# Stick-breaking scores as three passes over high and low parts, with one load of a logarithm and exponential table per block

### What does this kernel compute?

```python
def stick_breaking_attention(q, k, v):
    ...
    scale = D ** -0.5
    bounds = [(0, N_META)] + [(s, min(s + CHUNK, T)) for s in range(N_META, T, CHUNK)]
    for s0, s1 in bounds:
        z = jnp.einsum('bqhd,bkhd->bhqk', q[:, s0:s1].astype(f32), k[:, :s1].astype(f32)) * scale
        strict = jnp.arange(s1)[None, :] < jnp.arange(s0, s1)[:, None]
        log_1m = jnp.where(strict, jax.nn.log_sigmoid(-z), 0.0)
        after = lax.cumsum(log_1m, axis=3, reverse=True) - log_1m
        w = jnp.where(strict, jnp.exp(jax.nn.log_sigmoid(z) + after), 0.0)
        outs.append(jnp.einsum('bhqk,bkhd->bqhd', w, v[:, :s1].astype(f32)))
```

### What does the change do?

The scores become three passes in f32r over high and low parts of q and k, as in the projections. ScalarE makes the high parts (`heads_hi`, two copies of 128x528 per block), VectorE the low parts (`heads_lo`, two subtractions), and the exchange of partition halves moves from two f32 tensors (four transfers per block) to the four parts (twelve transfers per block, q's without the columns that are not read). ScalarE loads one table set by hand (`load_log_exp`) ahead of the first head's `soft` of a block, and the load of the exponential's table behind it goes; the logarithms are written over `spb`, `lbuf` goes. The small mask tile `never` is read from `never2`.

```diff
-            def turn_heads(i, b):
-                if isinstance(i, int) and i == 0:
-                    sp.wait_ge(zero_done, 1)
-                for c, src, dst in ((0, qs[b % 2], q_turned), (1, ks[b % 2], k_turned)):
-                    if isinstance(i, int):
-                        t = At(10, i, T_L1 + 5 * b + c)
-                        sp.wait_ge(pair_free[t.par], t.half + 1)
-                    for e in range(2):
-                        sp.dma_start(dst[HEAD * (1 - e):HEAD * (2 - e), :],
-                                     src[HEAD * e:HEAD * (e + 1), :]).then_inc(turned_in, 16)
+            def turn_heads(n):
+                sp.wait_ge(qklo_done, 2 * n + 2)
+                for e in range(2):
+                    to, own = slice(HEAD * (1 - e), HEAD * (2 - e)), slice(HEAD * e, HEAD * (e + 1))
+                    for src, dst in ((k_hi, kt_hi), (k_lo, kt_lo)):
+                        sp.dma_start(dst[to, :].bitcast(f32), src[own, :].bitcast(f32)).then_inc(turned_in, 16)
+                    for src, dst in ((q_hi, qt_hi), (q_lo, qt_lo)):
+                        sp.dma_start(dst[to, 0:N_META].bitcast(f32), src[own, 0:N_META].bitcast(f32)).then_inc(turned_in, 16)
+                        sp.dma_start(dst[to, N_META:].bitcast(f32), src[own, 256:T].bitcast(f32)).then_inc(turned_in, 16)
...
@@ def l1_pair(i):
-                        if c == 1 and not (isinstance(i, int) and b == 0):
+                        if c == 2 and not (isinstance(i, int) and b == 0):
                             wait_count(sp, z_done, 4 * i + 2 * b - 2)
-                            turn_heads(i, b - 1)
+                            turn_heads(2 * i + b - 1)
...
@@ def scores(n, b, e, behind=None):
                 if e == 0:
-                    pe.wait_ge(turned_in, 64 * (n + 1))
-                for k0, q0, w, bk, c0 in SB_PIECES:
-                    if e == 1 and c0 == 0:
-                        pe.wait_ge(wb_done, 3 * n + SB_ORDER.index(bk) + 1)
-                    at = HEAD * (e if bk < 2 else 1 - e)
-                    kk, qq = (ks[b], qs[b]) if bk < 2 else (k_turned, q_turned)
-                    pe.matmul(sp_[:, bk, c0:c0 + w], kk[at:at + HEAD, k0:k0 + P],
-                              qq[at:at + HEAD, q0:q0 + w], start=c0 == 0, stop=True, skip_group_check=True)
+                    pe.wait_ge(turned_in, 192 * (n + 1))
+                own, other = slice(HEAD * e, HEAD * (e + 1)), slice(HEAD * (1 - e), HEAD * (2 - e))
+                for p, (kk, qq, kt, qt) in enumerate(((k_hi, q_hi, kt_hi, qt_hi), (k_hi, q_lo, kt_hi, qt_lo),
+                                                      (k_lo, q_hi, kt_lo, qt_hi))):
+                    for k0, q0, w, bk, c0 in SB_PIECES:
+                        first = p == 0 and c0 == 0
+                        if e == 1 and first:
+                            pe.wait_ge(wb_done, 3 * n + SB_ORDER.index(bk) + 1)
+                        if bk < 2:
+                            keys, queries = kk[own, k0:k0 + P], qq[own, q0:q0 + w]
+                        else:
+                            at = 0 if q0 == 0 else N_META + q0 - 256
+                            keys, queries = kt[other, k0:k0 + P], qt[other, at:at + w]
+                        pe.matmul(sp_[:, bk, c0:c0 + w], keys, queries, start=first, stop=p == 2,
+                                  skip_group_check=True)
...
@@ ScalarE: def soft(n, e, between, behind=None):
-                    ins = act.activation(lbuf[:, at:at + w], sp_[:, b, 0:w], ACT.Abs)
+                    ins = act.activation(spb[:, at:at + w], sp_[:, b, 0:w], ACT.Abs)
                 ch.link(ins)
-                ch.link(act.activation(lbuf[:], lbuf[:], ACT.Exp, scale=-1.0))
+                ch.link(act.activation(spb[:], spb[:], ACT.Exp, scale=-1.0))
                 between()
                 for b, w, at in reversed(SB_BANKS):
-                    act.activation(lbuf[:, at:at + w], lbuf[:, at:at + w], ACT.Ln, bias=1.0).then_inc(l_done, 1)
+                    act.activation(spb[:, at:at + w], spb[:, at:at + w], ACT.Ln, bias=1.0).then_inc(l_done, 1)
...
+            def load_log_exp():
+                act.add_instruction(mybir.InstLoadActFuncSet(name=nc.get_next_instruction_name(),
+                                                             engine=mybir.EngineType.Activation,
+                                                             act_func_set_id=LOG_EXP_SET))
...
+            def heads_hi(i, b):
+                for c, (dst, src) in enumerate(((q_hi, qs), (k_hi, ks))):
+                    t = At(10, i, T_L1 + 5 * b + c)
+                    act.wait_ge(pair_free[t.par], t.half + 1)
+                    act.activation(dst[:], src[:], ACT.Copy).then_inc(qkhi_done, 1)
...
@@ ScalarE: def l1_block(i, b, out=0, following=6, turn=None):
+                load_log_exp()
                 soft(n, 0, between, behind)
-                load_exp()
                 weigh(n, 0)
                 split(4)
...
                 soft(n, 1, last)
+                if not out:
+                    heads_hi(i, b + 1)
                 split(following)
                 lru_root(n)
...
@@ VectorE: def l1_tile(i, b, c):
-                if c < 2:
-                    wait_count(ve, z_done, 2 * n - 2)
...
+            def heads_lo(n):
+                for c, (dst, src, hi) in enumerate(((q_lo, qs, q_hi), (k_lo, ks, k_hi))):
+                    ve.wait_ge(qkhi_done, 2 * n + c + 1)
+                    ve.tensor_tensor(dst[:], src[:], hi[:].bitcast(f32), ALU.subtract).then_inc(qklo_done, 1)
...
@@ VectorE: def l1_block(i, b, out=0, following=6, turn=None):
                 soft(n, 1)
+                if not out:
+                    heads_lo(n + 1)
                 split(following)
```

More of the change, by code:

```diff
@@ L62 @@
 LONG = 3
+LOG_EXP_SET = 6
 V_LAST = ((1, 400), (2, 448))
@@ L193, in build @@
         ident_b = sb("ident_b", [P, P], mybir.dt.bfloat16)
-        never = sb("never", [P, P], mybir.dt.bfloat16)
         never2 = sb("never2", [P, 448], mybir.dt.bfloat16)
@@ L248, in build @@
             with scope() as s3:
-                qs = [sb(f"qs{s}", [P, T], f32, s3) for s in range(2)]
-                ks = [sb(f"ks{s}", [P, T], f32, s3) for s in range(2)]
-                q_turned, k_turned = (sb(n, [P, T], f32, s3) for n in ("q_turned", "k_turned"))
+                qs, ks = (sb(n, [P, T], f32, s3) for n in ("qs", "ks"))
+                q_hi, q_lo, k_hi, k_lo = (sb(n, [P, T], f32r, s3) for n in ("q_hi", "q_lo", "k_hi", "k_lo"))
+                kt_hi, kt_lo = (sb(n, [P, T], f32r, s3) for n in ("kt_hi", "kt_lo"))
+                qt_hi, qt_lo = (sb(n, [P, N_META + T - 256], f32r, s3) for n in ("qt_hi", "qt_lo"))
                 vs, gt, xc, tr = vr[:, 0, :], vr[:, 1, :], gr[:, 0, :], gr[:, 1, :]
@@ L255, in build @@
                 sv_tok = [sb(f"sv_tok{s}", [P, NT, P], f32, s3) for s in range(2)]
-                lbuf = sb("lbuf", [P, CAUSAL], f32, s3)
                 spb = sb("spb", [P, CAUSAL], f32, s3)
@@ L350, in build @@
             sem(n) for n in ("sum_done", "sphi_done", "later_done", "lathi_done", "latlo_done"))
-        turned_in = sem("turned_in")
+        turned_in, qkhi_done, qklo_done = sem("turned_in"), sem("qkhi_done"), sem("qklo_done")
         prep_done, spl_done, spl_ln, zero_done = sem("prep_done"), sem("spl_done"), sem("spl_ln"), sem("zero_done")
@@ L425, in _ @@
                 l1_pair(i)
-            for c in range(2):
+            for c in range(3):
                 unit(At(0, 0, W_OUT1 + c), w_out1[c])
             sp.wait_ge(z_done, 14)
-            turn_heads(3, 1)
-            for c in range(2, KD):
+            turn_heads(7)
+            for c in range(3, KD):
                 unit(At(0, 0, W_OUT1 + c), w_out1[c])
@@ L671, in scores @@
                 if e == 0:
-                    pe.wait_ge(turned_in, 64 * (n + 1))
-                for k0, q0, w, bk, c0 in SB_PIECES:
-                    if e == 1 and c0 == 0:
-                        pe.wait_ge(wb_done, 3 * n + SB_ORDER.index(bk) + 1)
-                    at = HEAD * (e if bk < 2 else 1 - e)
-                    kk, qq = (ks[b], qs[b]) if bk < 2 else (k_turned, q_turned)
-                    pe.matmul(sp_[:, bk, c0:c0 + w], kk[at:at + HEAD, k0:k0 + P],
-                              qq[at:at + HEAD, q0:q0 + w], start=c0 == 0, stop=True, skip_group_check=True)
+                    pe.wait_ge(turned_in, 192 * (n + 1))
[13 more added lines that the diff above has]
+                                  skip_group_check=True)
                 if behind is not None:
                     behind()
-                pe.matmul(sp_[:, 0, 0:P - N_META], ident_b[:], never[:, N_META:P], start=False, stop=True,
+                pe.matmul(sp_[:, 0, 0:P - N_META], ident_b[:], never2[:, N_META:P], start=False, stop=True,
                           skip_group_check=True)
-                pe.matmul(sp_[:, 1, 0:P], ident_b[:], never[:], start=False, stop=True, skip_group_check=True)
```

(23 more changed lines are left out.)

### What does the profiler show before the change?

How to read it: one execution, slowest core, us unless ns; L and a number is a source line. 1 busy time by engine, 2 the same in 40 slices (tenths; PEclk the granted TensorE clock), 3 DMA queues, 4 the chain that set the end, 5 groups by cost and what they waited for, 6 DMA issues and landing times.

```text
span 1740.1 us, 34423 instructions
## 1 busy us (share of the span) xinstructions
PE 1726.4 (99%) x13556; PEld 1654.1 (95%) x13556; DVE 1184.5 (68%) x1713; ACT 772.7 (44%) x1068; POOL 7.6 (0%) x35
## 2 busy tenths in 40 slices
PE   9999999999999999999999999999999999999998
PEld 7999999999999999999999899999989999999887
DVE  7888767658457887884334777777775788888333
ACT  5455443234434232322223777777874423233222
POOL 0000000000000000000000000000000000000000
PEclk9999999999999999999999999999999999999999
DMA  4322232222222323223223222222222223223322
GB/s 161 125 85 86 98 104 79 74 73 73 61 97 85 96 85 92 89 94 100 86 83 104 77 70 79 76 74 82 76 62 89 94 89 91 96 86 109 100 85 80
DMA packets 43889, 154.22 MB, mean 89 GB/s; under 512 B 5137, under 2 KB 8209, under 8 KB 43169
## 3 DMA queue, kind: packets, MB, share of 16 engines
q1 hardware_dynamic: 42064, 146.10, 26.9%
q10 hardware_dynamic: 1744, 6.99, 1.1%
HBM read 146.62 MB, written 2.13 MB: 85 GB/s over the span
## 4 chain that ended last, share of the span: by engine, by line
PE 93%; DVE 4%; ACT 2%; issue 1%; DMA 0%; SPq 0%; DVEq 0%; ACTq 0%
PE gp L461 81%; PE small L678 2%; PE small L558 1%; PE small L729 1%; PE small L596 1%; PE small L506 1%; PE gp L837 1%; PE small L740 1%; DVE wlo L1359 1%; PE small L496 1%; PE small L700 1%; ACT whi L867 0%; DMA hT<-in 0%; PE small L489 0%; PE small L696 0%
## 5 line engine op out<-in xcount | busy, mean ns | idle before, releaser
L461 PE MATMUL gp<-hn_hi,whi 128*128 128x256 f32 (+2 forms) x3200 | 658.4, 287 | 1.5 <-DVE wlo L1359 0.6
L461 PE MATMUL gp<-hn_hi,wlo 128*128 128x256 f32 (+2 forms) x3200 | 647.2, 283 | 0.0
L461 PE MATMUL gp<-hn_lo,whi 128*128 128x256 f32 (+2 forms) x3200 | 645.9, 283 | 0.0
L867 ACT ACTIVATE whi<-raw 128x1024 fp32r<-128x1024 f32 (+1 forms) x248 | 273.0, 1101 | 678.4 <-PE gp L461 677.8
L1359 DVE TENSOR_TENSOR wlo<-raw,whi 128x1024 fp32r<-128x1024 f32 (+1 forms) x248 | 316.2, 1275 | 316.3 <-ACT whi L867 316.0
L461 PEld LDWEIGHTS gp<-hn_hi,whi 128*128 128x128 f32 x3200 | 500.3, 188 | 5.6 <-issue 1.8
L461 PEld LDWEIGHTS gp<-hn_lo,whi 128*128 128x128 f32 x3200 | 498.0, 188 | 0.0
L461 PEld LDWEIGHTS gp<-hn_hi,wlo 128*128 128x128 f32 x3200 | 497.2, 188 | 0.0
L461 PE MATMUL gp<-hid_hi,wlo 128*128 128x256 f32 (+1 forms) x506 | 132.3, 318 | 0.0
L461 PE MATMUL gp<-hid_hi,whi 128*128 128x256 f32 (+1 forms) x506 | 132.3, 318 | 0.0
L461 PE MATMUL gp<-hid_lo,whi 128*128 128x256 f32 (+1 forms) x506 | 131.9, 317 | 0.0
(11 more groups left out here) (277 smaller groups left out, 1862.1 us busy)
## 6 DMA issues: line engine op xcount, KB each, us to landing
raw<-in SPq DMA_DIRECT2D x217, 512.0 KB, 3.6
raw<-in SPq DMA_DIRECT2D x32, 704.0 KB, 4.1
cs_bc<-cs_scratch ACTq DMA_DIRECT2D x4, 1056.0 KB, 6.1
q_turned<-qs SPq DMA_DIRECT2D x16, 132.0 KB, 4.2
k_turned<-ks SPq DMA_DIRECT2D x16, 132.0 KB, 4.2
hT<-in SPq DMA_DIRECT2D x3, 528.0 KB, 6.7
out<-yT SPq DMA_DIRECT2D x6, 256.0 KB, 2.6
rdec<-in ACTq DMA_DIRECT2D x1, 1056.0 KB, 6.3
```

Source lines behind the costliest of these rows:

```text
L461: ins = pe.matmul(psum[:, h, c0:c0 + n_cols], wp[w.par][:, cols], rp[:, k0 + k, q0:q0 + n_cols], start=first and k == 0 and n == 0, stop=l ...
L867: act.activation(whi[w.par][:, 0:kt * P], raw[w.par][:, 0:kt * P], ACT.Copy).then_inc(hi_done, 1)
```

### How fast was the old version?

| | before |
|---|---|
| time, median of 3 runs | 1741.71 us (1741.26 to 1742.13) |
| the profiled execution's own time | 1741.78 us |
| its span in the profile | 1740.1 us |
| PE busy | 1726.4 us (99%) |
| DVE, ACT busy | 1184.5 us (68%), 772.7 us (44%) |
| the chain that ended last | PE 93%, DVE 4%, ACT 2%, issue 1% |
| granted TensorE clock, mean | 0.998 |
| scores of 16 heads | from about 955 us to 1287 us of the span |

### What was expected?

The prediction took TensorE to bound the kernel: shorter scores save 3.7 us, the earlier softplus gives back perhaps 0.5 us of short waits, and the exchange adds no wait, which made 1737.8 us, range 1734.0 to 1744.0.

### Faster or slower?

Slower: a run takes 0.63% more time than it did.

| | before | after |
|---|---|---|
| time, median | 1741.76 us (1741.17 to 1742.13) | 1752.63 us (1751.71 to 1753.96) |
| ratio after to before | | 1.0063, 95% interval 1.0053 to 1.0073 |
| span in the profile | 1740.1 us | 1750.1 us |
| PE busy | 1726.4 us | 1726.7 us |
| DVE, ACT busy | 1184.5, 772.7 us | 1193.2, 759.7 us |

What follows compares the result with a forecast made beforehand.

Steps and rivals of the forecast that it cites:

- The length of the scores: On TensorE, a head's scores from first piece to masks shrink from 1.73 to 1.5 us, saving 3.7 us over 16 heads.
- The feared other case: In the scores, f32r passes of the two halves do not run side by side: 2.58 us a head, 1755 us; slower had chance 0.15.
- "No wait" for the exchange: Transfers of the high and low parts are issued about one weight tile ahead of their use, so no wait is expected.
- The extra work on ScalarE and VectorE "counts little": Making high and low parts on ScalarE and VectorE counts little if parts arrive in time; TensorE's longest wait group was 0.9 us.
- The table loads: ScalarE's saved loads, 1.28 us each, count little; the earlier softplus may give back short waits, perhaps 0.5 us.

### Why was the prediction wrong?

The forecast was 1737.8 us, 3.9 us faster; the kernel takes 1752.6 us, 10.9 us slower. The main cause is the order of SyncE's queue in the last block: the load of the output projection's fourth weight tile stands behind the wait for the split q and k and behind the twelve transfers that exchange their halves, 0.64 us each; ScalarE waits for the tile, and TensorE stands still for 5.4 us and then works at half clock (granted 0.50). With that one load issued ahead of the transfers, and nothing else changed, the kernel took 1743.1 us: 9.5 of the 10.9 us are gone.

- **The length of the scores: right.** It was worked out from the pace of f32r passes elsewhere in the kernel (0.18 us for 400 columns, 0.11 us for narrow ones) and from the two row halves working side by side, as 1.5 us instead of 1.73. The trace shows 1.48 us, 0.25 us less for each of 16 heads, 4.0 us in all where TensorE keeps its full clock. Inside the turned half two errors cancel: from its start to the next one's the 272-column piece took 0.21 to 0.23 us and not 0.12, the narrow pieces 0.06 to 0.11 us and not 0.11 each, so that a pass came to 0.45 to 0.48 us against 0.45. The feared other case, halves that don't work side by side, did not happen; that its time, 1755 us, lies near the measured one is chance.
- **"No wait" for the exchange: the step that failed most.** The prediction issued the transfers about one weight tile ahead of their use and expected no wait there; it asked whether the exchanged parts reach their own reader in time. They do; no wait of the scores is listed. It didn't ask what stands behind them in the queue. Before, four transfers took 2.4 us and were all issued by 1238.3 us in the last block; now twelve take 7.6 us and start behind the splitting, at 1257.0 us. The late start alone doesn't do it: with six of the twelve transfers left out, which leaves one half of the last block's exchange undone, the wait fell from 5.4 to 1.4 us and the time to 1745.7 us. Twelve transfers with an early start were not tried.
- **The clock: not in the sum.** Behind the 5.4 us pause the granted clock was 0.50 for some 6 us and 0.84 on average over the next 6, an estimated 3.8 us of TensorE's work. The load moved ahead gave back 9.5 us, 4.1 more than the pause, which fits. Behind the pause of 1.4 us, in the one execution that was profiled, it stayed at 1.00.
- **The extra work on ScalarE and VectorE "counts little": wrong.** It was taken from the list of TensorE's waits, whose longest group was 0.9 us. With the load ahead and the splitting cut to 8 of 528 columns from the second block on (so most high and low parts are left out), the kernel took 1736.8 us, 6.3 us less than with it. Of this, 5.3 us arise at the gates, the small matmuls of the recurrence that read VectorE's convolution. In the kernel before, the convolution of the third block already ended just as TensorE came to the gates, 1035.87 against 1036.00 us; the subtractions ahead of it in VectorE's queue lengthened the block. The records of matmuls overlap by more than 0.1 us, so a wait that short leaves no line in the list.
- **The table loads: undersized.** They were given 0.5 us at most, from listed waits, and the forecast of 3.9 us counts 0.2 of it beside the 3.7 for the scores. Alone on the kernel before, they brought 2.1 us (ratio 0.9988, 0.9978 to 0.9997). Most of it, 1.7 us in the trace, comes from a wait that no list shows: in seven of the eight blocks TensorE waited 0.1 to 0.3 us for the low part of one weight tile, which VectorE makes behind the softplus, and with the logarithms 1.2 us earlier that wait goes.

Taken apart one after the other, the 10.9 us are 9.5 for the queue with pause and clock, 6.3 for the splitting, and -5.0 for what is left. These are steps from one kernel to the next, so that they add up is no test; the test is the -5.0. The scores by themselves would give -4.0 and the tables alone -2.1, 1.1 us more. Beside the trace of the kernel before, the one with the load moved and the splitting cut gains 4.0 us at the scores and 1.7 at the starts of weight tiles, and loses 0.9 at the gates: TensorE comes there earlier, and VectorE's convolution does not come as much earlier. How the 6.3 us divide between ScalarE's copies and VectorE's subtractions was not tried.

### What carries over to other kernels?

When a transfer in a queue is made to wait for later data, or is cut in more pieces, look at the next entries of that queue and at the first and last iteration, where the order of needs is shifted, and not only at the transfer's own reader. An engine that ends its work just as the bottleneck engine arrives has no slack even if no wait is listed; compare the end of its record with the start of the reader's, and the distance between the reader's starts with its usual pace. The Trainium skill, "DMA: Bandwidth & Descriptors", Rules for kernel authors, says that more issuing engines give no more bandwidth and save only the time of issue; here the issue time, 7.6 us for twelve transfers, was a large part of what held up the load, and no run tried a second queue.

### What did the runs show of the hardware?

An exchange transfer within SBUF occupied SyncE's queue for about 0.6 us whether it carried 132 KB or 4 KB (0.63 to 0.65 us from start to start in both cases). So cutting each part of q in two pieces to leave out unread columns put four more transfers into the queue, by these lengths an estimated 2.6 us; the exchange with whole parts was not tried. In one trace each, a pause of TensorE of 5.4 us dropped its clock to 1.2 GHz, and one of 1.4 us did not. Passes in f32r over 64 rows in the two halves of the array worked side by side: eighteen passes, 4080 columns in all, took 1.48 us. A load of ScalarE's tables occupied it for 1.28 us.
